# Rotary halves exchanged by DMA instead of products with a rotation matrix, and new orders of work in four stages

### Which function is being tuned?

```python
def rope(t, pos):
    ...
    t1, t2 = tf[..., :half], tf[..., half:]
    return jnp.concatenate([t1 * cos - t2 * sin, t2 * cos + t1 * sin], axis=-1).astype(t.dtype)
...
        if layer % 2 == 0:
            proj = h @ p['w_in_even'][e]
            u = proj[..., :o0]
            q = rope(proj[..., o0:o1].reshape(bsz, seq, N_HEADS, HEAD_DIM), pos)
            k = rope(proj[..., o1:o2].reshape(bsz, seq, N_KV_HEADS, HEAD_DIM), pos)
            y_a, h_re, h_im = s5_mixer(u, ...)
            y_b = swa_attention(q, k, v, past_k[e], past_v[e], p['attn_sinks'][e], start)
            x = x + jnp.concatenate([y_a, y_b], axis=-1) @ p['w_out_even'][e]
        else:
            gate_b, gate_c, z = jnp.split(proj, 3, axis=-1)
            z_conv, cm = causal_conv(gate_c * z, conv_mix_prev[o], p['conv_mix_w'][o])
            x = x + (gate_b * z_conv) @ p['w_out_odd'][o]
        h = rms_norm(x, p['norm_xattn'][layer])
        x = x + cross_attention(h, mem_k[layer], mem_v[layer], p['xattn_wq'][layer], p['xattn_wo'][layer])
        h = rms_norm(x, p['norm_ffn'][layer])
        f, cf = conv_ffn(h, conv_ffn_prev[layer], p['ffn_w_up'][layer], p['ffn_conv_w'][layer], p['ffn_w_down'][layer])
        x = x + f
```

### Which lines change?

In the input stage the five ROT products and their bank sets go (16 tiles become 11). ScalarE instead issues, for k and each q, four DMAs that copy 32 partitions each from QR, halves exchanged, into LNV (for q3 into Q); VectorE multiplies that by a sign (the negated row sums of ROT) and SIN in one instruction. In window attention the third and fourth piece of key-value products move one step earlier. In cross-attention ScalarE copies VX after the last query chunk, and not ahead of it. In ConvFFN GpSimd makes the first sum S1 ahead of a wait. In the conv mixer the output products of the group before move from between the C and V pairs to between the V and B pairs, and with them loads, weight parts, adds and scalings.

```diff
...
@@ -65,7 +65,9 @@
 INP = ["u0", "u1", "u2", "u3", "k", "v", "Rk", "q0", "VT", "q1", "Rq0", "q2", "Rq1", "q3", "Rq2", "Rq3"]
-INP_BLOCKS = [x for x in INP if x[0] != "R" and x != "VT"]
+INP_TILES = [x for x in INP if x[0] != "R"]
+INP_BLOCKS = [x for x in INP_TILES if x != "VT"]
+HALVES = {"R" + x: j for j, x in enumerate(("k", "q0", "q1", "q2", "q3"))}
 
@@ -75,7 +77,7 @@
 MIXER_SLOTS = {x: "gv"[j % 2] for j, x in enumerate(MIXER_PAIRS)}
-MIXER_BANKS = {x: "v" if x[1] == "B" else "g" for x in MIXER_PAIRS}
+MIXER_BANKS = {x: "g" if x[1] == "C" else "v" for x in MIXER_PAIRS}
 PRODUCTS = ("P1", "P5", "P6", "X0", "P7", "P2", "X1", "P3", "P4")
...
@@ -385,7 +388,7 @@
                                                                  {6: "ols", 10: "ola"}, "olb") + ["olc"])
-            xa[l] = Steps(sem(f"x{l}_act"), ["kh", "qh0", "qh1s", "qh1a", "vh", "qh1b"]
+            xa[l] = Steps(sem(f"x{l}_act"), ["kh", "qh0", "qh1s", "qh1a", "qh1b", "vh"]
                           + skew([("ex", 0), ("ph", 2)], 11, {5: "ohs", 9: "oha"}, "ohb") + ["ohc"])
...
@@ -722,17 +725,17 @@
             first_powers()
-            for j, x in enumerate(INP):
-                ps = pset(j % 2)
-                if x != "VT":
+            for x in INP:
+                if x in INP_BLOCKS:
+                    j = INP_TILES.index(x)
+                    ps = pset(j % 2)
                     dv.wait_ge(tile_done, T0["inp"] + j + 1)
-                if j == 0:
+                if x == "u0":
                     dv.wait_ge(n_rs["inp"], 6)
...
                     dv.wait_ge(mix_ld, 96)
-                    dv.wait_ge(*iact.at("u3S"))
-                if x == "Rq3":
-                    dv.wait_ge(tm_out, 16 * CK)
+                    dv.tensor_reduce(SIGN[:], ROT[:], AX.X, ALU.add, negate=True).then_inc(ivec.sem, 1)
+                    dv.wait_ge(*ivec.at("sign"))
                 if x in ("k", "q0", "q1", "q2", "q3"):
@@ -751,9 +754,11 @@
                     qr = QR[:, QSLOT[y], :]
-                    dv.tensor_tensor(tiled(dst), ps, tiled(SIN[:]), ALU.mult).then_inc(ivec.sem, 1)
-                    dv.wait_ge(*ivec.at(y))
+                    dv.wait_ge(mix_ld, 96 + 64 * (HALVES[x] + 1))
+                    src = dst if y == "q3" else LNV[:]
+                    dv.scalar_tensor_tensor(out=dst, in0=src, scalar=SIGN[:, 0:1], in1=SIN[:], op0=ALU.mult, op1=ALU.mult).then_inc(ivec.sem, 1)
                     dv.tensor_tensor(qr, qr, COS[:], ALU.mult).then_inc(ivec.sem, 1)
+                    dv.wait_ge(*ivec.at("sin_" + y))
                     dv.wait_ge(*ivec.at("cos_" + y))
...
@@ -1275,17 +1282,26 @@
 
-                    def between(k):
-                        if k == 0:
-                            op(gcol(0, 1), gcol(0, 0), b["b2"], ALU.add, te.at(x + "P6"), ac.at(x + "s1"))
-                    taps(g, 1, filled, between)
+                    def first_sum():
+                        op(gcol(0, 1), gcol(0, 0), b["b2"], ALU.add, te.at(x + "P6"), ac.at(x + "s1"))
+                    if g:
+                        down_add(g, 1)
+                        taps(g, 1, filled, lambda k: down_add(g, 2 + k))
+                        down_add(g, 4)
+                        scale(g, 0)
+                        down_add(g, 5)
+                        scale(g, 1)
+                        down_add(g, 6)
+                        down_add(g, 7)
+                        first_sum()
+                    else:
+                        taps(g, 1, filled, lambda k: None if k else first_sum())
                     op(gcol(1, 0), gcol(0, 0), b["b2"], ALU.add, te.at(x + "P7"), v.at(f"{g}c1"))
                     op(gcol(1, 1), gcol(1, 0), b["b3"], ALU.subtract, v.at(x + "U3"))
-                    if g:
-                        scale(g, 0)
                     op(tapc(0, 2), b["x0"], tapc(0, 2), ALU.mult, te.at(x + "X0"), v.at(f"{g}sm0"))
-                    scale(g, 1)
-                    op(tapc(1, 1), gcol(1, 1), tapc(1, 1), ALU.mult, v.at(f"{g}sm1"), ac.at(f"{g}nb1"))
+                    if g == 0:
+                        scale(g, 1)
+                    op(tapc(1, 1), gcol(1, 1), tapc(1, 1), ALU.mult, v.at(x + "C22") if g else v.at("0sm1"), ac.at(f"{g}nb1"))
                     op(tapc(0, 0), b["b1"], tapc(0, 0), ALU.mult, te.at(x + "P2"))
@@ -1314,13 +1330,8 @@
                     first_pair(g)
-                    down_add(g, 0)
                     again(g, 0, v.at(f"{g}Cr12"))
-                    down_add(g, 1)
-                    down_add(g, 2)
                     again(g, 1, v.at(f"{g}Cr21"))
-                    for m in range(3, KT):
-                        down_add(g, m)
                     second_pair(g)
@@ -1438,12 +1449,12 @@
             pe.wait_ge(kv_copy, 16)
-            evac = {x: iact.at("VTb") if x == "VT" else ivec.at("sin_" + x[1:] if x[0] == "R" else x) for x in INP}
+            evac = {x: iact.at("VTb") if x == "VT" else ivec.at(x) for x in INP_TILES}
             n = N0["inp"]
-            for j, x in enumerate(INP):
+            for j, x in enumerate(INP_TILES):
                 s = j % 2
                 if j >= 2:
-                    pe.wait_ge(*evac[INP[j - 2]])
+                    pe.wait_ge(*evac[INP_TILES[j - 2]])
                 if x == "q2":
@@ -1452,13 +1463,6 @@
                         mm = pe.transpose(PS[0:w, 3 * s + t // 4, (t % 4) * P:(t % 4 + 1) * P], VTT[:, c0:c0 + w], IDENT[:])
-                    mm.then_inc(tile_done, 1)
-                elif x[0] == "R":
-                    pe.wait_ge(*ivec.at(x[1:]))
-                    if x == "Rk":
-                        pe.wait_ge(mix_ld, 96)
-                    for c in range(NCH):
-                        mm = pe.matmul(PS[:, 3 * s + c, 0:CW], ROT[:], chunk(QR[:, QSLOT[x[1:]], :], c), start=True, stop=True)
                     mm.then_inc(tile_done, 1)
@@ -1530,6 +1534,8 @@
                 for b in range(4):
+                    if b == 2 and pair is not None:
+                        kv_pair(pair, 2)
                     if b >= 2:
@@ -1539,7 +1545,7 @@
                 if pair is not None:
-                    kv_pair(pair, 2)
+                    kv_pair(pair, 3)
                 pe.wait_ge(*ab_vec.at("PTd", j))
@@ -1548,8 +1554,6 @@
                 mm.then_inc(ab_pe.sem, 1)
-                if pair is not None:
-                    kv_pair(pair, 3)
 
...
@@ -2022,10 +2026,10 @@
                     pair(f"{g}C", {"P1": v.at(f"{p}BU3"), "P6": v.at(f"{p}Bx0"), "X0": v.at(f"{p}Bx1"), "X1": v.at(f"{p}BC21")})
+                    pair(f"{g}V", {"P6": v.at(f"{g}CC11"), "P4": v.at(f"{g}Cx1")})
                     pe.wait_ge(*v.at(f"{p}lo1"))
                     down(g)
-                    pair(f"{g}V", {"P1": (add[q], 8 * g - 1), "P5": (add[q], 8 * g)})
-                    pair(f"{g}B", {"P6": v.at(f"{g}VC11"), "P4": v.at(f"{g}Vx1")})
+                    pair(f"{g}B", {"P6": (add[q], 8 * g - 1), "P4": (add[q], 8 * g)})
                 tail_down(n + 4, q, 23, v.at("3lo00"), v.at("3lo12"), v.at("3BC21"), v.at("3lo01"), v.at("3lo10"))
@@ -2138,15 +2142,15 @@
                     sp.wait_ge(*lo.at(f"{g - 1}BS4"))
-                    load(y, 0, b + 1)
-                    load(y, 1, b + 2)
+                    load(y, 0, b + 3)
+                    load(y, 1, b + 6)
                     sp.wait_ge(*lo.at(f"{g}CS4"))
+                    load(x, 0, b + 1)
+                    load(x, 1, b + 2)
+                    sp.wait_ge(*lo.at(f"{g}D1"))
                     load(x, 0, b + 4)
+                    sp.wait_ge(*lo.at(f"{g}D3"))
                     load(x, 1, b + 7)
-                    sp.wait_ge(*lo.at(f"{g}D1"))
-                    load(y, 0, b + 3)
-                    sp.wait_ge(*lo.at(f"{g}D3"))
-                    load(y, 1, b + 6)
                 sp.wait_ge(*lo.at("3VS4"))
@@ -2300,10 +2304,14 @@
 
-                def early_operands(x, i, count, between=None):
-
+                def first_sum(x, i, count):
                     pool.wait_ge(*past(raw[1 if x == "g" else 3], count))
                     weight_sum(x, "S1", "A21", "A22", ALU.add, i)
+
+                def early_operands(x, i, count, between=None):
+
+                    if between is None:
+                        first_sum(x, i, count)
                     half_low(x, "A11", i)
@@ -2349,6 +2357,7 @@
                 lo_block(n + 3, 1)
+                first_sum("g", 0, 16)
                 pool.wait_ge(*fv0[l].at("hid0"))
...
@@ -2434,12 +2443,10 @@
                 for g in (1, 2, 3):
-                    early_operands(f"{g}C")
-                    third_operand(f"{g}C")
-                    late_operands(f"{g}C")
-                    for h in range(4):
-                        down_low(g, h)
-                    for x in "VB":
+                    for x in "CVB":
+                        if x == "B":
+                            for h in range(4):
+                                down_low(g, h)
                         early_operands(f"{g}{x}")
@@ -2575,12 +2582,14 @@
```

(75 more changed lines are left out.)

### What does the profiler show before the change?

One profiled execution on the slowest core, in us unless ns is written; L12 is line 12 of the kernel. 1 busy time (PEld: TensorE's weight loads), 2 busy tenths in 40 slices (PEclk: granted clock), 3 DMA queues, 4 the chain that ended last, 5 costly groups with the idle time before them and its releaser, 6 DMA issues.

```text
span 2824.1 us, 45480 instructions
## 1 busy us (share of the span) xinstructions
PE 2764.1 (98%) x17449; PEld 2699.9 (96%) x17449; DVE 1782.0 (63%) x2332; ACT 979.9 (35%) x1792; POOL 1470.7 (52%) x922
## 2 busy tenths in 40 slices
PE   9999999999999999999999999999999999999997
PEld 9986799999999999999999999999999999999997
DVE  8867446545856665666667655854576565556666
ACT  5216644333622222222252222432362232222224
POOL 0206315222766666665578666722267666665664
PEclk9999999999999999999999999999999999999999
DMA  9383331120011111111111111111101111111111
GB/s 321 119 182 137 137 94 60 52 68 30 31 56 50 45 45 59 54 50 45 45 31 61 45 45 46 53 60 59 38 31 46 60 45 45 45 64 55 45 45 62
DMA packets 71174, 187.66 MB, mean 66 GB/s; under 512 B 7296, under 2 KB 28160, under 8 KB 69776
## 3 DMA queue, kind: packets, MB, share of 16 engines
q1 hardware_dynamic: 50944, 156.84, 16.6%
q10 hardware_dynamic: 20112, 29.19, 3.6%
HBM read 167.44 MB, written 21.59 MB: 67 GB/s over the span
## 4 chain that ended last, share of the span: by engine, by line
PE 85%; DVE 6%; ACT 4%; POOL 3%; issue 1%; DMA 0%; SPq 0%; ACTq 0%; POOLq 0%; DVEq 0%
PE PS L1341 19%; PE PS L1343 19%; PE PS L1342 19%; PE PS L1796 6%; PE PS L1798 6%; PE PS L1797 6%; PE PS L1490 2%; POOL RSTD L2217 2%; POOL WL L2378 1%; PE PS L1961 1%; PE PS L1963 1%; PE PS L1962 1%; PE PS L1690 1%; PE PS L1547 1%; DVE TAPF L998 1%
## 5 line engine op out<-in xcount | busy, mean ns | idle before, releaser
L1341 PE MATMUL PS<-XH,WH 128*128 128x352 f32 x1856 | 604.9, 326 | 6.3 <-issue 2.3
L1343 PE MATMUL PS<-XH,WL 128*128 128x352 f32 x1856 | 599.2, 323 | 0.0
L1342 PE MATMUL PS<-XL,WH 128*128 128x352 f32 x1856 | 596.9, 322 | 0.0
L1341 PE MATMUL PS<-HH,WH 128*128 128x352 f32 x1680 | 543.8, 324 | 7.1 <-POOL WL L2208 3.4
L1343 PE MATMUL PS<-HH,WL 128*128 128x352 f32 x1680 | 538.8, 321 | 0.0
L1342 PE MATMUL PS<-HL,WH 128*128 128x352 f32 x1680 | 538.5, 321 | 0.0
L2208 POOL TENSOR_TENSOR WL<-WR,WH 128x1024 fp32r<-128x1024 f32 x65 | 166.7, 2566 | 564.3 <-ACT WH L2483 564.3
L1341 PEld LDWEIGHTS PS<-XH,WH 128*128 128x128 f32 x1856 | 349.0, 188 | 12.2 <-issue 5.0
L1342 PEld LDWEIGHTS PS<-XL,WH 128*128 128x128 f32 x1856 | 350.1, 189 | 1.1
L1343 PEld LDWEIGHTS PS<-XH,WL 128*128 128x128 f32 x1856 | 350.4, 189 | 0.0
L1341 PEld LDWEIGHTS PS<-HH,WH 128*128 128x128 f32 x1680 | 315.0, 188 | 10.6 <-POOL WL L2208 5.3
(11 more groups left out here) (447 smaller groups left out, 5960.7 us busy)
## 6 DMA issues: line engine op xcount, KB each, us to landing
WR<-in_w SPq DMA_DIRECT2D x132, 512.0 KB, 3.6
LNV<-in_w SPq DMA_DIRECT2D x46, 512.0 KB, 3.5
RA<-in_w SPq DMA_DIRECT2D x46, 512.0 KB, 4.2
WK<-in_w SPq DMA_DIRECT2D x16, 512.0 KB, 4.9
XR<-in_x ACTq DMA_DIRECT2D x8, 528.0 KB, 5.7
X<-in_x SPq DMA_DIRECT2D x8, 528.0 KB, 7.2
out_y<-X SPq DMA_DIRECT2D x6, 704.0 KB, 3.3
WX<-in_w SPq DMA_DIRECT2D x8, 512.0 KB, 6.1
```

Source lines behind the costliest of these rows:

```text
L1341: pe.matmul(out, h, rh, start=start, stop=False)
L1342: pe.matmul(out, h, rl, start=False, stop=False)
L1343: return pe.matmul(out, l, rh, start=False, stop=stop)
```

### How fast was the old version?

| what | value |
|---|---|
| median of 3 runs | 2825.66 us (2824.64 to 2825.84) |
| profiled execution | 2825.98 us, span 2824.1 us |
| TensorE products busy | 2764.1 us (98%) |
| VectorE, ScalarE, GpSimd busy | 1782.0, 979.9, 1470.7 us |
| chain that ended last | TensorE 85%, VectorE 6%, ScalarE 4%, GpSimd 3% |
| granted clock of TensorE, mean | 0.993 of full speed |
| VectorE, one eviction of a tile of 128x1056 into QR | 1.26 us |
| loads of X (XR), 528 KB each, issue to landing, median | 5.7 us |

### Faster or slower?

The edit hardly moved the run time (+0.17%).

The changed kernel takes 2829.52 us (median of 19 runs, 2826.49 to 2834.97), the kernel before 2825.4 us (19 runs, 2822.05 to 2827.95): a ratio of 1.0017, 95% interval 1.001 to 1.0023. It is slower, by 4 us, where 10 us less was forecast; the time lies outside the forecast's range (2807 to 2823 us), and inside the 0.2% to which the forecast gave a chance of 0.18.

The account below looks back on a forecast made before the run. TensorE, busy 98% of the span, was taken to set the end. Gains of 4 (input stage), 3 (cross-attention), 2.5 (PT waits) and 1.5 us (mixer and ConvFFN) summed to 11 us, so 2815 us, range 2807 to 2823.

Parts of the forecast that it names:

- the first scores at 202 us, "4 us gained": End of input stage: without the ROT products the scores start near 202 rather than 206 us, 4 us gained.
- q3's tile to be done 5.7 us earlier: Input stage: with three of the five ROT tiles gone ahead of it, q3 is done some 5.7 us earlier.
- a landing of about 4 us: Input stage: q3's halves land by DMA in about 4 us, estimated from 5.7 us for a similar-sized load from memory.
- the rival that the forecast named to itself: Input stage and mixer: late q3 transfers, lower TensorE clock, mixer waits for weight slots; 10 us lost, 2834 us; slower 0.08.
- Cross-attention, 3 us forecast: Cross-attention: the 3.5 us wait for XQL mostly goes, VX's copy no longer ahead of the last query chunk: 3 us.
- Window attention, 2.5 us forecast: Window attention: the 2.9 us wait on PT goes behind the key-value product pieces now put there: 2.5 us.
- ConvFFN, a small gain forecast: Mixer and ConvFFN together: of 1.9 us waiting on weight low parts, 1.5 us gained.
- Mixer, "otherwise hidden": Conv mixer: beyond the 1.5 us shared with ConvFFN, its new order is hidden under products.

### Why was the prediction wrong?

**The cause of the loss: the exchange by DMA in the input stage.** With the ROT products put back alone, and every new order kept, the kernel took 2817.1 us, against 2829.5 us with the exchange by DMA and 2825.4 us before the change. The products removed were 9.5 us of TensorE's time, and TensorE's busy time did fall by 10.0 us; the stage up to the first scores became 11.1 us longer all the same (147.0 us for 135.9; with the products back, 134.3). A short product between two tiles kept TensorE at work. A transfer in its place lies on the path from one engine to the next, and everything behind it in the order of those engines waits too.

**The step that failed: the first scores at 202 us, "4 us gained".** The forecast took q3's tile to be done 5.7 us earlier, with three ROT tiles gone ahead of it, and allowed for the way of its transfers and a landing of about 4 us. The scores came at 217.4 us; before, at 206.16. The forecast did see that ScalarE, in order, puts q3's transfers and the KR writes (eight writes to scratch memory) ahead of the BT copies (transposed powers, copied out of PSUM). Three things went otherwise.

- It put nothing for a wait ahead of q3, so that TensorE would reach the end of q3 5.7 us earlier (it reached it 2.4 us later: VectorE evicts q3 at 199.06 instead of 196.68). VectorE waited 2.29 us for k's halves, took 2.93 us instead of 1.26 for the product with them, and then made powers for 9 us ahead of q0's eviction, the last of them in 4.31 us instead of 2.29 beside GpSimd. TensorE stood 7.1 us, and the tile after it took 14.2 us at a granted clock of 0.65, where it takes 11.3 at 1.00. With the powers made after the eviction the wait was gone, and the kernel took 2824.95 us, 4.6 us less. The clock was low there all the same, 0.50 and 0.72 in the windows from 160 to 180 us, against 0.68 and 0.81 before the change; what makes it fall there was not tried.
- It took the KR writes to leave about when they did, at 175.94 us. They left at 195.67: they stood behind q1's and q2's halves, and q2's halves wait for q1's sin product, which waits for q1's halves, which stood behind the writes of cm (four more to scratch memory). So TensorE waited 12.0 us for BT. With the KR writes issued ahead of q2's halves that wait was 4.5 us and the kernel took 2827.0 us.
- It took 4 us for the landing whatever else moves. In the changed kernel q3's halves landed in 2.4 us, with the DMA engines free, so this term was no part of the loss there; what landed late was the last KR write, in 8.8 us beside two loads of 1 MB (ER and EI), where it took 3.5 us ahead of them in the kernel with the powers made later. The term showed once q3's halves left earlier: 7.0 us beside ER and EI with the KR writes issued first, and 7.7 us with the powers made later. With the powers later and these loads held back it was 2.3 us and the kernel took 2819.61 us, 5.3 us less than with the powers later alone. The Trainium skill's page "DMA: Bandwidth & Descriptors", section "Queues, rings and completion order", says that each DMA engine takes turns, packet by packet, between the queues that have work for it; these landings agree with that.

Of the rival that the forecast named to itself, the part on the input stage is what happened: q3's transfers late, and a lower clock with the idle stretch (0.74 and 0.75 in the windows from 200 to 220 us, where it had been 1.00). The other part, a loss in the mixer, is not: that stage gained. The rival's own sum is off: 10 us lost on 2825.66 us give 2835.7 us, not 2834.

**Cross-attention, 3 us forecast, nothing found.** The waits for XQL (the low part of the queries), 3.5 us, did go, as forecast. But the waits for PX (the exponentials, which ScalarE makes) rose from 1.7 to 5.3 us, so that the two together are as long as before (5.2 and 5.3 us). The lengths of these stages differ only by the clock: a stage of this kind took 253.9 or 254.0 us in the executions in which the granted clock stayed full there, and 254.9 to 255.4 us where it fell once, as it did in both stages before the change (255.1 and 254.9 us). The 1.2 us that the first of them seemed to gain is that. The longer wait for PX probably comes from the copy of VX (the memory's values), which now stands ahead of ScalarE's work on PX; this is read from the order and was not tried by itself.

**Window attention, 2.5 us forecast, 3.4 us found.** The waits for PT (the transposed probabilities) fell from 2.9 to 0.2 us. In the six kernels with the new order this stretch was 3.1 to 5.7 us shorter than before, 5.0 us with the ROT products back. This term held.

**ConvFFN, a small gain forecast, a loss of 4.9 us found.** Making a weight sum on GpSimd before a wait looked free. With this alone put back the kernel took 2824.98 us, and both ConvFFN stages had their old lengths. The early sum makes the first tiles wait more (3.9 us of named waits for 2.7 in the first of the two stages), and the granted clock dips after them (0.83 in one window of ten us, 1.7 us of full-clock time, which is enough for the other 1.3 us of that stage's 2.5). The waits are longer because GpSimd's instructions now run beside products of VectorE that TensorE waits for: one of 128x32 took 1.30 us instead of 0.18 and ended with GpSimd's sum, one of 128x1058 took 4.18 us instead of 2.23 (read from the rows with and without the early sum).

**Mixer, "otherwise hidden", 5.7 us found.** The forecast gave the mixer and the ConvFFN 1.5 us together for weight low parts. In the mixer the listed waits of TensorE fell from 6.1 to 3.2 us: the wait of 2.7 us at the tail for weight low parts is gone, and the rest of the low parts fell from 1.9 to 1.2 us. The forecast had not counted the tail's wait. The other 2.8 us stand in no listed wait, and where they come from stays open.

So the orders gained 8 us (2817.1 against 2825.4 us), about what the forecast had given them (7 us), but that is luck, for other terms make it up. In the profile of the kernel with the ROT products back, the mixer gained 5.3 us, the stretch with window attention 5.0 and the input stage 1.6, whose stretch at the lower clock was shorter (0.73 and 0.93 from 160 to 180 us, for 0.68 and 0.81), and the ConvFFN lost 5.0. The exchange cost 12.4 us, where it was to give 4.

### What carries over to other kernels?

Three products, 1.9 us between two tiles, can be cheaper than a transfer that takes no time of TensorE: ask what stands behind the transfer in the issuing engine's order, what the receiving engine does after its wait, and what else the DMA engines move then. Ask too which VectorE products an instruction moved on GpSimd will run beside. When a wait is moved into an engine that works in order, follow its next evictions and copies until the first that TensorE needs. Weigh a new gap of TensorE with the clock after it, not by its length alone: here the tile behind a wait of 7.1 us took 2.9 us longer than at the full clock.

### What did the runs show of the hardware that was not expected?

- Four transfers of 132 KB from one part of on-chip memory to another landed in 2.3 to 2.4 us with the DMA engines free, and in 7.0 to 7.7 us beside two loads of 1 MB. Issuing the four took ScalarE's queue 2.46 us, 0.6 us each.
- A wait of 2.1 to 2.2 us, in a stage where TensorE is otherwise full, was followed by a fall of the granted clock to its lower level (0.83 on average over a window of ten us in the changed kernel), in both ConvFFN stages of all five kernels with the early sum. In the kernel before and in the one in which the sum was put back, the longest wait there was 1.7 us, and the clock fell in neither stage.
- VectorE's products of two operands in on-chip memory, 128x2048, took 2.3 us in the input stage. Those that began while GpSimd worked on the low part of a weight, three in each of the seven kernels, took 3.2 to 4.5 us, and every one of them ended 2.15 us after GpSimd did: as if it had begun only about then.
